# Gated mixing inside the last u slab with four banks, a compact first slab, and masks that open the score accumulation

### What is the reference?

```python
# even mixer (layer 0): the 16 columns ev_w_in[:, 1536:1552] are the low-rank decay input
# (16 of the columns of h @ w_in); differential attention has a causal mask
# odd mixer (layer 1): dilated attention, 3 groups with their own masks
def mixer_c(h, w_in, v_g, w_sp, b_sp, w_out):          # the last layer
    b, n = h.shape[:2]
    z = jax.nn.gelu(h @ w_in)
    u, v = jnp.split(z, 2, axis=-1)
    v = rms_norm(v, v_g)
    vc = v.reshape(b, n // CHUNK, CHUNK, GMLP_GROUPS, GMLP_GROUP_DIM)
    sv = jnp.einsum('gpq,bnqgc->bnpgc', w_sp, vc) + b_sp.T[None, None, :, :, None]
    return (u * sv.reshape(b, n, GMLP_WIDTH)) @ w_out
```

### What was edited?

Three parts. (1) The last u slab has the mixing matmuls between its steps, after steps 2, 5 and 7, into four banks instead of two; VectorE writes the gated product over u, ScalarE and VectorE make `h_hi` and `h_lo` from there, and the splitting of the slab after next by ScalarE and VectorE comes later in their order. (2) The first slab holds only its 16 columns (128 x 128, 64 KB), the stream has one slab less, its first matmuls have 16 weight columns, and ScalarE loads the table of Ln and Exp ahead of the squares. (3) In the differential and the odd attention the mask matmul comes first and opens the accumulation, and the masks of the groups 1 and 2 are one matmul of 256 columns instead of two of 128.

```diff
-            for s in range(2):
-                sp.dma_start(raw[:, s, :], stream[s]).then_inc(raw_loaded[s], 16)
+            sp.dma_start(raw[:, 0, 0:NRANK], w_rank).then_inc(raw_loaded[0], 16)
+            sp.dma_start(raw[:, 1, :], stream[0]).then_inc(raw_loaded[1], 16)
...
+                        slab_split(n0)
+                        for kc in range(DC):
+                            unit_ready(norm, 8 * at // HS + kc)
+                            w = slice(16 * kc, 16 * kc + 16)
+                            last = three(acc[n0 % 2][0][0:16, at:at + HS], whi[:, n0 % 2, w], wlo[:, n0 % 2, w],
+                                         h_hi[:, kc, at:at + HS], h_lo[:, kc, at:at + HS], kc == 0, kc == DC - 1)
...
-            def masked(dst, lhsT, rhs, col, mask):
-
-                mm(dst, lhsT, rhs, start=True, stop=False)
-                w = mask.shape[1]
-                return mm(dst[:, col:col + w], ident_r[:], mask, start=False, stop=True)
+            def mask(dst, cols):
+
+                mm(dst, ident_r[:], cols, start=True, stop=False, skip_group_check=True)
+
+            def onto_mask(dst, lhsT, rhs):
+
+                return mm(dst, lhsT, rhs, start=False, stop=True, skip_group_check=True)
...
                 for c in range(2):
-                    mm(dst[c][:, 0:(t + 1) * P], bq[64 * c:64 * c + 64, hd, t * P:(t + 1) * P],
-                       bk[64 * c:64 * c + 64, hd, 0:(t + 1) * P], start=True, stop=False)
+                    mask(dst[c][:, t * P:(t + 1) * P], causal_r[:])
                 for c in range(2):
-                    last = mm(dst[c][:, t * P:(t + 1) * P], ident_r[:], causal_r[:], start=False, stop=True)
+                    last = onto_mask(dst[c][:, 0:(t + 1) * P], bq[64 * c:64 * c + 64, hd, t * P:(t + 1) * P],
+                                     bk[64 * c:64 * c + 64, hd, 0:(t + 1) * P])
...
-                    masked(dst[0], oq[:, hh, r * P:(r + 1) * P], okk[:, hh, :], 0, ko_r[:, KO_NEAR + r * S:KO_NEAR + (r + 1) * S])
-                    for g, k in ((1, KO_G1), (2, KO_G2)):
-                        last = masked(dst[1][:, (g - 1) * P:g * P], oq[:, 2 * g + hh, r * P:(r + 1) * P],
-                                      okk[:, 2 * g + hh, r * P:(r + 1) * P], 0, ko_r[:, k:k + P])
+                    mask(dst[0], ko_r[:, KO_NEAR + r * S:KO_NEAR + (r + 1) * S])
+                    mask(dst[1][:, 0:2 * P], ko_r[:, KO_G1:KO_G1 + 2 * P])
+                    onto_mask(dst[0], oq[:, hh, r * P:(r + 1) * P], okk[:, hh, :])
+                    for g in (1, 2):
+                        last = onto_mask(dst[1][:, (g - 1) * P:g * P], oq[:, 2 * g + hh, r * P:(r + 1) * P],
+                                         okk[:, 2 * g + hh, r * P:(r + 1) * P])
...
-            for i in (6, 7):
-                slab_out(s + i, (s + i) % 2, h_hi, h_lo, DC, S)
-            pe.wait_ge(cmix["v"], TT)
-            pe.wait_ge(stage_loaded, 112)
-            for g in range(8):
-                if g >= 2:
-                    pe.wait_ge(cmix["sv"], g - 1)
+
+            def c_mix(g):
+
+                if g == 0:
+                    pe.wait_ge(cmix["v"], TT)
+                    pe.wait_ge(stage_loaded, 112)
+                if g >= 4:
+                    pe.wait_ge(cmix["sv"], g - 3)
                 for t in range(TT):
-                    last = mm(aux[2 + g % 2][:, t * P:(t + 1) * P], vt[:, t, g * P:(g + 1) * P], wsp[:, g, :],
+                    last = mm(aux[g % 4][:, t * P:(t + 1) * P], vt[:, t, g * P:(g + 1) * P], wsp[:, g, :],
                               start=True, stop=True)
                 last.then_inc(cmix["mixed"], 1)
...
+            slab_out(s + 6, (s + 6) % 2, h_hi, h_lo, DC, S)
+            slab_out(s + 7, (s + 7) % 2, h_hi, h_lo, DC, S,
+                     after={2: lambda: c_mixes(0, 4), 5: lambda: c_mix(4), 7: lambda: c_mixes(5, 8)})
...
@@ scalar
-            act.wait_ge(par_loaded, 32)
-
+            load_ln_exp()
             for k in range(8):
                 square("mix0", k)
-            for b in range(2):
-                act.wait_ge(raw_loaded[b], 16)
-                A(whi[:, b, :], raw[:, b, :], ACT.Copy).then_inc(whi_done, 1)
-            load_ln_exp()
+            act.wait_ge(raw_loaded[0], 16)
+            A(whi[:, 0, 0:NRANK], raw[:, 0, 0:NRANK], ACT.Copy).then_inc(whi_done, 1)
+            act.wait_ge(raw_loaded[1], 16)
+            A(whi[:, 1, :], raw[:, 1, :], ACT.Copy).then_inc(whi_done, 1)
+            act.wait_ge(par_loaded, 32)
             inverse("mix0")
...
-            c_u(3)
-            for j in range(8):
-                split_hi(SPLIT["c"][0] + j, h_hi[:, j, :])
+            s = slab_of("c_in", 7)
+            act.wait_ge(slab_done, s + 1)
+
+            def c_hi(j):
+                act.wait_ge(stg_ready, SPLIT["c"][0] + j + 1)
+                A(h_hi[:, j, :], u[:, j, :], ACT.Copy).then_inc(hi_done, 1)
+
+            c_hi(0)
+            for j in range(2):
+                A(u[:, 6 + j, :], acc[s % 2][j][:], ACT.Gelu_apprx_tanh).then_inc(cmix["u"], 1)
+            for j in range(1, 6):
+                c_hi(j)
+            split_next(s)
+            c_hi(6)
+            c_hi(7)
...
@@ vector
-            for i in range(8):
+            for i in range(7):
                 s = slab_of("c_in", i)
...
-                src = aux[2 + g % 2][:].rearrange("p (t n) -> p t n", n=P)
+                src = aux[g % 4][:].rearrange("p (t n) -> p t n", n=P)
...
-                stg_free(n0 + g)
-                V.tensor_tensor(stg[:, (n0 + g) % 2, :], sv[:, g % 2, :], u[:, g, :], ALU.mult).then_inc(stg_ready, 1)
+                if g >= 6:
+                    dve.wait_ge(cmix["u"], g - 5)
+                V.tensor_tensor(u[:, g, :], sv[:, g % 2, :], u[:, g, :], ALU.mult).then_inc(stg_ready, 1)
+
+            def c_lo(j):
+                dve.wait_ge(hi_done, n0 + j + 1)
+                V.tensor_tensor(h_lo[:, j, :], u[:, j, :], h_hi[:, j, :].bitcast(F32), ALU.subtract).then_inc(lo_done, 1)
+
+            for g in range(6):
+                c_gate(g)
+            c_lo(0)
+            c_gate(6)
+            c_lo(1)
+            c_lo(2)
+            c_gate(7)
+            for j in range(3, 8):
+                c_lo(j)
+            split_next(slab_of("c_in", 7))
...
@@ gpsimd
-            split_h("c")
```

More of the change, by code:

```diff
@@ L42 @@
 WPOOL = 512
+NRANK = 8 * 16
+HR = NRANK // 2
 GROUPS = [(0, 8), (8, 16), (16, FC)]
@@ L158 @@
 KE_GLA, KE_SCAN, NEVEN = 0, 128, 640
-KO_NEAR, KO_G1, KO_G2, NODD = 0, 2048, 2176, 2304
+KO_NEAR, KO_G1, KO_G2, NODD = 0, 2048, 2048 + P, 2304
 KA_ROT, KA_COS, KA_SIN, KA_CNT, NA = 0, 128, 640, 1152, 1152 + 2048
@@ L176, with build @@
 NBLOCK = 2 * N_MOD * DC
-def build(nc, stream, mod_stream, c_rows, params, xT, ctxT, keep, k_even, k_odd, k_a, w_a2, pool_w, w_spT, b_sp, out):
+def build(nc, w_rank, stream, mod_stream, c_rows, params, xT, ctxT, keep, k_even, k_odd, k_a, w_a2, pool_w, w_spT, b_sp, out):
     def ts(i, n):
@@ L323, in build @@
         poolm = {k: sem(f"poolm_{k}") for k in ("diff", "mixed")}
-        cmix = {k: sem(f"cmix_{k}") for k in ("ss", "rs", "v", "mixed", "sv")}
+        cmix = {k: sem(f"cmix_{k}") for k in ("ss", "rs", "v", "mixed", "sv", "u")}
         DIFF_U = [(hd, t) for hd in range(4) for t in range(TT)]
@@ L388, in loads @@
                         load(a + j + 2 * i, (a + j) % 2,
-                             stream[bass.ds(a + j + 2 * i, 1), :, :].rearrange("a p n -> (a p) n"))
+                             stream[bass.ds(a - 1 + j + 2 * i, 1), :, :].rearrange("a p n -> (a p) n"))
                 if (b - a) % 2:
-                    load(b - 1, (b - 1) % 2, stream[b - 1])
+                    load(b - 1, (b - 1) % 2, stream[b - 2])
             first = slab_of("conv1", 8)
@@ L445, in stat, with first_pair @@
                 mm(aux[0][:, a:b], mean_of[D], ss[:, a:b], start=True, stop=True).then_inc(stat_done, 1)
-            def first_pair(norm, js0=(0, 1)):
+            def first_pair(norm):
                 n0 = slab_of(HALVED[norm][2]) if norm in HALVED else slab_of("even_in")
-                js = (js0, (0, 1))
                 if norm not in HALVED:
                     for at in (0, HS):
[L453 to L460, removed]
+                        slab_split(n0)
[4 more added lines that the diff above has]
+                                         h_hi[:, kc, at:at + HS], h_lo[:, kc, at:at + HS], kc == 0, kc == DC - 1)
+                        if at:
+                            last.then_inc(slab_done, 1)
+                        slab_split(n0 + 1)
+                        for kc in range(DC):
+                            last = half_out(n0 + 1, kc, DC, (0, 1), h_hi, h_lo, at)
+                        if at:
+                            last.then_inc(slab_done, 1)
                     return
@@ L466, in first_pair @@
                     for i in range(2):
-                        half_out(n0 + i, kc, DC, js[i], h_hi, h_lo, 0, norm)
+                        half_out(n0 + i, kc, DC, (0, 1), h_hi, h_lo, 0, norm)
```

(46 more changed lines are left out.)

### Where does the old version spend its time?

One profiled execution on the slowest core, in us unless ns is written; L12 is line 12 of the kernel. 1 busy time (PEld: TensorE's weight loads), 2 busy tenths in 40 slices (PEclk: granted clock), 3 DMA queues, 4 the chain that ended last, 5 costly groups with the idle time before them and its releaser, 6 DMA issues.

```text
span 3396.5 us, 48090 instructions
## 1 busy us (share of the span) xinstructions
PE 3308.1 (97%) x17856; PEld 2820.7 (83%) x17856; DVE 1790.4 (53%) x2205; ACT 1223.1 (36%) x1582; POOL 1041.1 (31%) x513
## 2 busy tenths in 40 slices
PE   7989999999989999999999999999999999999999
PEld 7768888888878888998888877988888888988887
DVE  5465876543368856457655556664552245262222
ACT  4344433343344423543322346422242223442221
POOL 2111222211112222554444232343423332233332
PEclk9989999999999999999999999999999999999999
DMA  4212433321214433444544220454432243213222
GB/s 149 75 38 75 150 141 119 129 89 50 87 63 161 144 117 111 171 171 173 198 167 167 108 96 8 146 194 148 164 110 91 95 167 112 100 64 110 94 92 99
DMA packets 69900, 402.66 MB, mean 119 GB/s; under 512 B 7520, under 2 KB 10096, under 8 KB 31088
## 3 DMA queue, kind: packets, MB, share of 16 engines
q1 hardware_dynamic: 46400, 318.79, 26.1%
q10 hardware_dynamic: 23344, 81.73, 6.7%
HBM read 398.39 MB, written 2.10 MB: 118 GB/s over the span
## 4 chain that ended last, share of the span: by engine, by line
PE 90%; DVE 3%; ACT 2%; issue 2%; POOL 1%; DMA 1%; SPq 0%; DVEq 0%; ACTq 0%; POOLq 0%
PE banks L509 23%; PE banks L510 23%; PE banks L511 23%; PE banks L420 3%; PE banks L421 3%; PE banks L422 3%; PE banks L526 2%; PE banks L528 2%; PE banks L527 2%; ACT whi L925 1%; PE banks L579 1%; POOL wlo L2143 1%; DMA raw<-stream 1%; PE banks L837 1%; PE banks L850 1%
## 5 line engine op out<-in xcount | busy, mean ns | idle before, releaser
L2143 POOL TENSOR_TENSOR wlo<-raw,whi 128x512 fp32r<-128x512 f32 x283 | 718.8, 2540 | 2003.5 <-ACT whi L925 1989.3
L509 PE MATMUL banks<-h_hi,whi 128*128 128x512 f32 (+1 forms) x2752 | 1042.6, 379 | 14.4 <-POOL wlo L2143 7.3
L510 PE MATMUL banks<-h_lo,whi 128*128 128x512 f32 (+1 forms) x2752 | 1034.2, 376 | 0.0
L511 PE MATMUL banks<-h_hi,wlo 128*128 128x512 f32 (+1 forms) x2752 | 1034.1, 376 | 0.0
L925 ACT ACTIVATE whi<-raw 128x2048 fp32r<-128x2048 f32 x281 | 536.9, 1911 | 527.4 <-PE banks L511 523.9
L1441 DVE TENSOR_TENSOR wlo<-raw,whi 128x1536 fp32r<-128x1536 f32 x281 | 521.6, 1856 | 304.7 <-ACT whi L925 304.4
L509 PEld LDWEIGHTS banks<-h_hi,whi 128*128 128x128 f32 x2752 | 518.4, 188 | 115.4 <-issue 20.4
L510 PEld LDWEIGHTS banks<-h_lo,whi 128*128 128x128 f32 x2752 | 518.5, 188 | 95.6 <-issue 3.3
L511 PEld LDWEIGHTS banks<-h_hi,wlo 128*128 128x128 f32 x2752 | 518.5, 188 | 93.9
L509 PE MATMUL banks<-mid_hi,whi 128*128 128x512 f32 (+1 forms) x1136 | 424.6, 374 | 6.3 <-POOL wlo L2143 5.2
L510 PE MATMUL banks<-mid_lo,whi 128*128 128x512 f32 (+1 forms) x1136 | 423.7, 373 | 0.0
(11 more groups left out here) (274 smaller groups left out, 4008.9 us busy)
## 6 DMA issues: line engine op xcount, KB each, us to landing
raw<-stream SPq DMA_DIRECT2D x299, 1024.0 KB, 4.8
mraw<-mod_stream ACTq DMA_DIRECT2D x144, 512.0 KB, 3.3
x<-xT SPq DMA_DIRECT2D x8, 256.0 KB, 5.3
out<-x SPq DMA_DIRECT2D x8, 256.0 KB, 2.1
ka<-k_a ACTq DMA_DIRECT2D x1, 1600.0 KB, 7.4
ko<-k_odd ACTq DMA_DIRECT2D x1, 1152.0 KB, 5.1
crow<-c_rows ACTq DMA_DIRECT2D x1, 1024.0 KB, 6.6
cx<-ctxT SPq DMA_DIRECT2D x1, 1024.0 KB, 7.6
```

Source lines behind the costliest of these rows:

```text
L509: mm(o, hi, a_hi[:, kc, 0:T], start=(kc == 0), stop=False)
L510: mm(o, hi, a_lo[:, kc, 0:T], start=False, stop=False)
L511: last = mm(o, lo, a_hi[:, kc, 0:T], start=False, stop=(kc == K - 1))
L2143: G.tensor_tensor(wlo[:, slot, WD:], raw[:, slot, WD:], whi[:, slot, WD:].bitcast(F32), ALU.subtract)\
```

### What were the times without the change?

| | before |
|---|---|
| median of 3 runs | 3395.38 us |
| profiled execution, its own time | 3398.26 us |
| profiled execution, span | 3396.5 us |
| granted TensorE clock, mean | 0.991 |
| PE busy | 3308.1 us (97%) |
| VectorE, ScalarE, GpSimd busy | 53%, 36%, 31% |
| PE in the chain that ended last | 90% |
| DMA | 402.66 MB, mean 119 GB/s |

### What was predicted before the run?

PE was taken as the bound (97% busy, 90% of the chain of waits). 8 + 3.3 + 1.5 = 12.8 us less gave 3382.6 us, range 3377 to 3389; chances 0.88 faster, 0.08 within 0.2%, 0.04 slower.

### What happened to the run time?

| | before | after |
|---|---|---|
| median | 3395.38 us | 3381.34 us |
| lowest to highest (5 runs each) | 3394.8 to 3398.59 | 3377.26 to 3382.67 |
| profiled execution, its own time | 3398.26 us | 3382.32 us |
| profiled execution, span | 3396.5 us | 3380.5 us |

The account below looks back on a forecast made before the run.

Parts of the forecast that it names:

- the largest term: Last mixer's gated mixing placed inside the last u slab: 9.0 us less some friction, worth 8 us.
- the 9.0 us beyond the matmul work: Last slab to output projection: PE waits 9.0 of 16.8 us for VectorE, whose product and mixing alternate through two banks.
- friction: At the last mixer's gated mixing: an allowance taken off the 9.0 us of waits, leaving 8 us.
- strongest way to slower: Products staying at 1.64 us delay output projection 4 us more; masks first cost 0.25 us in 32 units: 3404 us.
- The start: First slab: compact slab and earlier table load let PE start near 18.3 instead of 21.55, 3.3 us less.
- The merged masks: Odd attention: one mask matmul fewer in 16 odd units, 0.1 us each, 1.5 us less.
- The order alone is worth nothing: Differential and odd attention: putting masks ahead of scores gains nothing by itself.

### Why was the prediction right, and where it was off?

**The forecast.** It said 12.8 us less, 3382.6 us; measured were 14.0 us less, 3381.34 us. The direction, the size and the largest term held; what the largest term was made of did not, and two terms that were off cancel in part.

**The main cause.** It is the mixing of the last layer. Before, there were 16.8 us between the last u slab and the output projection, in which TensorE mixed eight groups through two banks and waited four times for VectorE. With the parts of the diff for this mixer alone the kernel took 3388.13 us, 7.9 us less than before, and the stretch from the last mixer's v slabs to the end of the trace is 7.5 us shorter in every kernel with this part. The prediction had 8 us.

**A step of it that was wrong in kind.** The prediction said that the 9.0 us beyond the matmul work were TensorE waiting for VectorE, whose gated product takes turns with the mixing through two banks. Only 2.5 us were such waits. Another 3.7 us were one wait ahead of the first gate: VectorE's program had the split of a weight slab (its low part, `wlo`) in front of all gates (the scale and bias that read the mixed bank), that split waited for ScalarE to round the slab, and the first gate started at 2974.11 us although the first two groups were mixed by 2971.2. The remaining 2.7 us were the mixing matmuls themselves at the lower clock: behind that wait the granted clock was 0.55 from 2974 to 2981 us, and 24 records took 5.49 us that take 2.84 us in the new place, where the mean clock is 1.00. The change moved the weight split behind the gates too, so that all three went and the sum came out; to that extent the 8 us were luck. How much the later split, the four banks and the place inside the slab each give was not tried. A later split alone might give back most of the 3.7 and the 2.7 us; this is argued from the one timeline and not shown.

**What was taken as friction.** The prediction took 1 us off for it. It was 1.5 us: the projection started 9.0 us earlier, then stopped twice for low and high parts. The longer stop, 0.66 us of idle time, came because one product of VectorE took 1.74 us instead of 0.69 beside a GpSimd split. The prediction's strongest way to slower had these products stay at 1.64 us, and took that for a wait for the two staging slots. The wait for a slot was the 0.6 us ahead of such a product; the 1.64 us itself was the product beside GpSimd's split of the activations, and ended 0.55 us behind it. That split is no longer GpSimd's work; beside a split of a weight slab it struck in full once in eight products.

**The start.** The prediction said that TensorE would start at 18.3 us instead of 21.55, 3.3 us less. It started at 19.39 us, 2.2 us less. The statistics were ready 3.3 us earlier; the step that failed is the one behind them. The first normalised unit is a VectorE instruction that reads SBUF. It started 0.5 us after the statistics, because VectorE was still at its own split of the second slab, and it took 1.48 us, where it took 0.78 us before, because GpSimd's split of the same slab ran until 18.05 us. Some of it came back by the end of the first slab: 2.9 us in the trace of the changed kernel, 2.3 us in two other traces with this part. With this part alone the kernel took 3392.81 us (3.2 us less, a ratio of 0.9992 with an interval from 0.9983 to 1.0001).

**The merged masks.** The prediction had 0.1 us for each of the 16 units of the odd attention, 1.5 us. The odd attention is 1.0 to 1.1 us shorter in each of the four traces with its new masks. The size is nearly right; the cause is not separated, as the new order of the masks came with the merging.

**"The order alone is worth nothing."** This term was put at nothing without a reason, and the traces are against it. With the mask last TensorE needs 2.48 us from the value matmuls of a unit of the differential attention to the next transposes, with the mask first 2.22 us, for the same matmuls at a granted clock of 1.00. Over the stage its busy time is 54.0 to 54.5 us with the new order and 55.8 to 56.2 us with the old, at the same mean clock of 0.86, and the stage with what follows it is 1.0 us shorter on average (584.1 to 585.5 us in three traces, 585.7 to 586.0 us in four). It is work of TensorE that is saved, and not the clock; why the one order needs less is not shown. The times agree without being clear of their intervals: the new order in the differential attention alone gave 1.6 us, and putting the old one back into the changed kernel cost 3.05 us by the medians, 2.4 us when each is taken against its own series. The 3.8 us by which this stage is shorter in the trace of the changed kernel than in that of the kernel before are another matter: they belong to that one execution before, whose mean clock was 0.77 there. A kernel with the same code up to the last layer had the stage at 46.5 us instead of 50.5, as had all others with the old order (46.5 to 46.9).

**The sum.** By the traces of several kernels: 7.5 us for the mixing, 2.3 to 2.9 for the start, 1.0 to 1.1 for the odd masks and about 1 for the order, 12 to 12.5 us. The prediction's 12.8 us had the start 0.4 to 1.0 us too large, the mixing and the odd masks 0.5 us each, and the order 1 us too small. The 16.0 us between the two profiled spans contain 3.8 us that belong to the one execution before, and the measured 14.0 us have an interval from 12 to 19 us that holds the sum. What is left of the 14.0 us can be the clock of single executions: at a mean clock of 0.993 the spans are 3380.0 us on average for the changed kernel (two executions) and 3392.4 us for the kernel before (nine, in another series), 12.4 us apart. One number does not fit well: with both mask changes alone the kernel took 5.4 us less, with an interval from 2 to 8 us, and the traces account for some 2 to 3 us of it. The rest is open.

### What carries over to other kernels?

Where TensorE waits for another engine, look first at what that engine's program puts ahead of the instruction waited for: here 3.7 of 6.2 us were one weight split in the wrong place. Count with a wait the matmuls that run at the lower clock behind it. A matmul pipeline that takes turns with another engine can be placed inside the matmul work before it, even if that work grows by as much; here this and a later split gave back 7.5 us together. When a wait at the start is removed, look at what other engines do to the first instruction behind it; two splits of a slab that nobody needed yet cost 1.1 us here. The order of a mask and a score matmul is worth a look in the rows: here it was 0.26 us of TensorE's time in a unit. Two traces of one execution each do not settle 4 us of a stage whose clock changes; further kernels with the same stage in them do.

### What did the runs show of the hardware?

The length of a stage with pauses of TensorE differs between executions of the same code by 4 us in 50: from 46.5 to 50.5 us, with mean granted clocks of 0.86 and 0.73 over 50.5 us up to the last exponential. The whole span goes with it: in one series of the kernel before it is 3395.7 us on average in the six executions with a mean clock of 0.991, 3394.2 us in the twelve with 0.992 and 3392.4 us in the nine with 0.993. The Trainium skill, page "TensorE: Matmul & The Clock Gate", section "What's actually happening", has the clock at one of two levels, 1.2 or 2.4 GHz, depending on how busy the engine has been; the stretches here agree, with 0.50 and 1.00 where one level holds.

A VectorE instruction with two SBUF inputs that starts beside a GpSimd split ends a fixed time behind it. The product of 512 columns, 0.69 us alone, ended 0.54 or 0.55 us behind GpSimd's instruction in all six cases around the mixing (four before, with 0.97, 1.64, 1.64 and 1.67 us, and two after, with 0.99 and 1.74 us); the first normalised unit, 0.47 us alone, ended 0.3 us behind it in both kernels (0.78 and 1.48 us). The other way round, GpSimd's split of the activations took 1.78 or 1.79 us where it began 0.04 us after such a product, and 1.26 to 1.30 us where it did not.

At a granted clock of 1.00 the same value, mask and score matmuls of one unit of the differential attention took 2.48 us with the masks behind the scores and 2.22 us with the masks between values and scores.
